# mLSTM recurrence: the denominators' square moves to ScalarE, and their floored value becomes a 129th column of the squares

## The chip, the cores and the metric

The kernel runs on the 8 cores of one Trainium2 chip. Each core computes one element of the batch by itself; the cores exchange nothing. The metric is device time in microseconds of the slowest core, as the median of several runs. In the profile the engines of a core are PE (TensorE: matmuls into PSUM, its weight loads shown as PEld), DVE (VectorE), ACT (ScalarE), POOL (GpSimd, which also issues DMAs) and SP (which only issues DMAs).

## The reference, cut to what matters

The program is a whole decoder layer: a normalised input, a projection, attention with forgetting gates on eight heads, a chunkwise mLSTM on four heads of 128, an output projection, and a gated convolutional FFN. The change lies in the mLSTM and the normalisation of its heads:

```python
def step(carry, inp):
    C, n, m = carry
    ...
    qk = jnp.einsum('bhld,bhsd->bhls', qb, kb) * w_intra
    num = jnp.einsum('bhls,bhsd->bhld', qk, vb) + w_inter[..., None] * jnp.einsum('bhvd,bhld->bhlv', C, qb)
    den = jnp.sum(qk, axis=-1) + w_inter * jnp.einsum('bhd,bhld->bhl', n, qb)
    h = num / jnp.maximum(jnp.abs(den), jnp.exp(-m_row))[..., None]
    ...
m_hf = m_hf * lax.rsqrt(jnp.mean(m_hf * m_hf, axis=-1, keepdims=True) + EPS)
mlstm_o = (merge_heads(m_hf) * g_mlstm_head[l].astype(jnp.float32)).astype(x.dtype)
mlstm_o = jax.nn.sigmoid(mo) * mlstm_o
```

The division by the floored denominator and the normalisation over a head fold into one factor: with D the floored denominator, h times its inverse root mean square is num / sqrt(mean(num²) + EPS·D²). So the kernel needs for each row and head the mean of num², plus max(EPS·den², EPS·exp(-2m)), and of that sum the power -1/2.

## The kernel before, in words

Rows of the sequence lie on 128 partitions; the mLSTM runs in 16 chunks of 128 rows, all four heads side by side in the columns. Engines run their own queues in the order in which the code is written, and semaphores tie them together. There is no scheduler.

The mLSTM stage (`pool_m`, `pe_m`, `act_m`, `dve_m`) has two halves of eight chunks. A half first projects queries, keys and gates with their convolution; then comes its recurrence, a loop over its chunks. The two loops are called the first and the second loop here. For chunk c the engines do, each in this order:

- TensorE: the output matmuls of c (`ncol`, into PSUM bank 4 or 5 in turn, and the denominators `DEN`, four columns of bank 6), the state's matmuls (`dcol`, banks 6 and 7), scores and key transposes of c+1, the transpose `pe_yt` of Y of c-2, and the V projection of c+2 (`pe_v`). The output matmuls of c wait for Y of c-2, which is read out of the same bank, and for the state's bf16 copy of c-1.
- VectorE: `dve_state` (the new state `CT`, from PSUM and the decayed state `CD`), `dve_den` (a copy of the denominators), `dve_p` (P of c+1), `dve_y` (Y of c-1, four products out of PSUM), `dve_norm_m` (EPS·den² into `E2`, its maximum with the floor in `GE`, the row sum of the squares, and the addition of both into `RR`).
- ScalarE: `act_r` (logarithm and exponential that make the power -1/2 of `RR` of c-1), `act_sq` (the squares of num, `SQ4`), `act_cb` (the state's bf16 copy), `act_kt`, `act_ot` (the copy of a transposed Y of c-2) and `act_v` (copies out of PSUM).
- GpSimd: `pool_vw`, `pool_cd`, `pool_wk`, three products of 128x512 or 128x516 a chunk that scale V, the state and the mask, and in the first four chunks of the second loop two loads of output weights each.

At the end of the first loop the transpose of Y of the next to last chunk stands ahead of the second half's projections on TensorE. It waits for the copy (`act_ot`) of the transpose before it. After the second loop a barrier of all engines (`end_stage`) ends the stage.

Of the kernel before, what the change touches and what calls it, by code (L numbers as in the profile page):

```python
# [8 lines left out]
F32 = mybir.dt.float32  # L9
BF16 = mybir.dt.bfloat16  # L10
AF = mybir.ActivationFunctionType
ALU = mybir.AluOpType
# [5 lines left out]
EPS = 1e-6  # L18
# [19 lines left out]
def build_nc(debug_taps=False):  # L38
# [17 lines left out]
    pe, act, dve, pool, sp = nc.tensor, nc.scalar, nc.vector, nc.gpsimd, nc.sync  # L56
# [4 lines left out]
    with ExitStack() as st:  # L61

        def sem(name):
            return st.enter_context(nc.semaphore(name))

        def sbt(stack, name, F, dt):
            return stack.enter_context(nc.sbuf_tensor("sb_" + name, [128, F], dt))
# [5 lines left out]
        PS = [PSALL[:, i * 512:(i + 1) * 512] for i in range(8)]  # L73
# [73 lines left out]
        with ExitStack() as phB:  # L147
# [479 lines left out]
            with ExitStack() as ph:  # L627
# [8 lines left out]
                P = [sbt(ph, f"Pm{i}", 512, BF16) for i in range(2)]  # L636
                KT = [sbt(ph, f"KT{i}", 512, BF16) for i in range(2)]
                VW = [sbt(ph, f"VW{i}", 516, BF16) for i in range(2)]
                SQ4 = [sbt(ph, f"SQ4_{i}", 512, F32) for i in range(2)]
                Y = [sbt(ph, f"Ym{i}", 512, BF16) for i in range(2)]  # L640
                CT = sbt(ph, "CT", 516, F32)
                CD = sbt(ph, "CDm", 516, F32)
# [4 lines left out]
                MB = sbt(ph, "MB", 68, F32)  # L647
                GARG = sbt(ph, "GARG", 256, F32)
                GE = sbt(ph, "GE", 256, F32)
                SSQ = sbt(ph, "SSQ", 64, F32)  # L650
                E2 = sbt(ph, "E2m", 64, F32)
                DN = sbt(ph, "DNm", 4, F32)
                RR = sbt(ph, "RRm", 64, F32)
                WG, DECAY, FLOOR, WGN = 0, 64, 128, 192

# [20 lines left out]
                s_pv = sem("pe_pv")  # L676
                s_dl = sem("pe_delta")
                s_cd = sem("pool_cdec")
                s_ct = sem("dve_ct")
                s_cb2 = sem("act_cb")  # L680
                s_sqm = sem("act_sqm")
                s_ssq = sem("dve_ssq")
                s_dn = sem("dve_den")
                s_e2 = sem("dve_e2")
                s_tt = sem("dve_tt")
                s_rr = sem("act_rr")
# [10 lines left out]
                def h129(ap):  # L697
                    return ap.rearrange("p (h l) -> p h l", h=4)
# [7 lines left out]
                DEN = PS[6][:, 384:388]  # L706
# [4 lines left out]
                def h4(ap):  # L711
                    return ap.rearrange("p (h l) -> p h l", h=4)
# [201 lines left out]
                def act_conv(n):  # L914
                    p, ch = n % 2, n % 8
                    act.wait_ge(s_mps, n + 1)
                    if n >= 3:
                        act.wait_ge(s_qk, n - 2)
                    if n < 8:
                        act.activation(TAILS[:, ch * 3:(ch + 1) * 3], PSALL[:, 1024 * p + 1021: 1024 * p + 1024], AF.Copy)  # L920
                    act.activation(ACM[n % 3], PSALL[:, 1024 * p: 1024 * (p + 1)], AF.Identity,  # L921
                                   bias=smalls[:, C_MCB + ch: C_MCB + ch + 1],
                                   scale=smalls[:, C_MCW + ch * 4 + 3: C_MCW + ch * 4 + 4]).then_inc(s_macc, 1)
# [7 lines left out]
                def act_tanh(t):  # L931
                    act.wait_ge(s_mops, t + 1)
                    if t >= 2:
                        act.wait_ge(s_gp, t - 1)
                    act.activation(SIG[t % 2], PS[4 + t % 2], AF.Tanh, scale=0.5).then_inc(s_sig, 1)

                def act_v(c):
                    act.wait_ge(s_mvp, c + 1)
                    if c >= 3:
                        act.wait_ge(s_dl, c - 2)  # L940
                    act.activation(AP(V[c % 3], 516, 0, [[129, 4], [1, 128]]), h4(PS[0]), AF.Copy).then_inc(s_mv, 1)
# [5 lines left out]
                def act_sq(c):  # L947
                    act.wait_ge(s_pv, c + 1)
                    if c >= 2:
                        act.wait_ge(s_tt, c - 1)  # L950
                    act.activation(SQ4[c % 2][:], PS[4 + c % 2], AF.Square, scale=128.0 ** -0.5).then_inc(s_sqm, 1)

                def act_r(c):
                    act.wait_ge(s_tt, c + 1)
# [4 lines left out]
                def act_ot(c):  # L959
                    act.wait_ge(s_ytp, c + 1)  # L960
                    act.activation(AP(OT, 16384, 4 * 2048 + c * 128, [[2048, 4], [1, 128]]),
                                   h4(PS[3].bitcast(BF16)[:, 0:512]), AF.Copy).then_inc(s_ot, 1)

                def act_m():
                    for half in range(2):
                        c0 = half * 8
                        for i8 in range(8):
                            act_conv(c0 + i8)
                            if half == 1 and i8 == 0:
                                act_ot(7)  # L970
                            if i8:
                                act_tanh(c0 + i8 - 1)
                                act_silu(c0 + i8 - 1)
                        act_tanh(c0 + 7)
                        act_v(c0)
                        act_v(c0 + 1)
                        act_silu(c0 + 7)
                        if half == 0:
                            act.wait_ge(s_gcd, 13)
                            act.activation(GE[:, 0:64], GARG[:, 0:64], AF.Exp, bias=kcol[:, 1:2]).then_inc(s_gca, 1)  # L980
                            act.activation(GE[:, 64:128], GARG[:, 64:128], AF.Exp).then_inc(s_gca, 1)
                            act.activation(GE[:, 128:192], GARG[:, 128:192], AF.Exp, bias=kcol[:, 3:4], scale=2.0).then_inc(s_gca, 1)
                            act.activation(GE[:, 192:252], GARG[:, 192:252], AF.Exp, bias=kcol[:, 1:2]).then_inc(s_gca, 1)
                        act_kt(c0)
                        for c in range(c0, c0 + 8):
                            if c > c0:
                                act_r(c - 1)
                            act_sq(c)
                            if c < 15:
                                act_cb(c)  # L990
                            if c + 1 < c0 + 8:
                                act_kt(c + 1)
                            if c - 2 >= c0:
                                act_ot(c - 2)
                            if c + 2 < c0 + 8:
                                act_v(c + 2)
                        act_r(c0 + 7)
                        act_ot(c0 + 6)
                    act_ot(15)
# [47 lines left out]
                    dve.tensor_scalar(GARG[:, 128:192], GARG[:, 128:192], 50.0, None, ALU.min).then_inc(s_gcd, 1)  # L1047
                    dve.tensor_tensor(GARG[:, 192:252], AI[:, 0:60], MB[:, 8:68], ALU.subtract).then_inc(s_gcd, 1)

                def dve_den(c):  # L1050
                    dve.wait_ge(s_pv, c + 1)
                    if c >= 2:
                        dve.wait_ge(s_rr, 2 * (c - 1))
                    dve.tensor_copy(DN[:], DEN).then_inc(s_dn, 1)

                def dve_norm_m(c):
                    c4 = slice(c * 4, (c + 1) * 4)
                    dve.wait_ge(s_dn, c + 1)
                    dve.scalar_tensor_tensor(E2[:, c4], DN[:], EPS, DN[:], ALU.mult, ALU.mult).then_inc(s_e2, 1)
                    dve.wait_ge(s_e2, 2 * c + 1)  # L1060
                    dve.tensor_tensor(E2[:, c4], E2[:, c4], GE[:, FLOOR + c * 4: FLOOR + c * 4 + 4], ALU.max).then_inc(s_e2, 1)
                    dve.wait_ge(s_sqm, c + 1)
                    dve.tensor_reduce(SSQ[:, c4], h4(SQ4[c % 2][:]), mybir.AxisListType.X, ALU.add).then_inc(s_ssq, 1)
                    dve.wait_ge(s_ssq, c + 1)
                    dve.wait_ge(s_e2, 2 * (c + 1))
                    dve.tensor_tensor(RR[:, c4], SSQ[:, c4], E2[:, c4], ALU.add).then_inc(s_tt, 1)

                def dve_state(c):
                    dve.wait_ge(s_dl, c + 1)
# [24 lines left out]
                def dve_m():  # L1094
                    for half in range(2):
                        c0 = half * 8
                        for i8 in range(8):
                            dve_taps(c0 + i8)
                            if half == 0:
                                if i8 == 0:  # L1100
                                    dve_g_a()
                                if i8 == 2:
                                    dve_g_b()
                                if i8 == 4:
                                    dve_g_c()
                        dve_p(c0)
                        for c in range(c0, c0 + 8):
                            if c < 15:
                                dve_state(c)
                            dve_den(c)  # L1110
                            if c + 1 < c0 + 8:
                                dve_p(c + 1)
                            if c > c0:
                                dve_y(c - 1)
                            dve_norm_m(c)
                        dve_y(c0 + 7)
# [380 lines left out]
```

## Time and profile before

| what | us |
|---|---|
| median of 3 runs (1059.52 to 1062.76) | 1060.59 |
| the profiled execution | 1055.56 |
| its span, first to last instruction of the slowest core (core 1) | 1054.0 |
| spans of the other cores | 1047.8 to 1052.2 |
| TensorE busy | 923.5 (88%) |
| VectorE busy | 684.9 (65%) |
| ScalarE busy | 527.6 (50%) |
| GpSimd busy | 297.8 (28%) |

Busy shares are means over stages that have different limits. The two loops lie between about 365 and 406 us and between 456 and 498 us on core 1. All rows below are of core 1. A timeline row gives the start and the time of one instruction, or of a run of equal ones (x4), then engine, line, operation, output and inputs; in brackets stands how long the engine stood idle before it, and what released it. A row that starts before the one ahead of it has ended shows that instructions overlap in the pipeline.

### The profile page before, as it was taken

To read this page: it belongs to the slowest core of one execution; us is meant where nothing else is said; L and a number is where in the kernel's file an instruction comes from. 1 tells how busy PE (TensorE), PEld (TensorE's weight loads), DVE (VectorE), ACT (ScalarE), POOL (GpSimd) and SP (SyncE) were. 2 spreads that over 40 slices of the span, in tenths; PEclk is the share of its full clock that TensorE was granted. 3 is DMA by queue.
4 is the path that set the end of the run, shared out by engine and by line. 5 is a ranking of instruction groups with operands and counts; after the bars stand their busy time and mean duration, and the time that the engine had idled before them with its cause. 6 is when DMAs were issued, how large, how long until landed. Compare 5 with 4: busy or idle time off the path is not lost.

```text
span 1054.0 us, 15846 instructions; the slowest of 8 cores (1047.8 to 1054.0 us)
## 1 busy us (share of the span) xinstructions
PE 923.5 (88%) x5237; PEld 442.9 (42%) x5237; DVE 684.9 (65%) x740; ACT 527.6 (50%) x849; POOL 297.8 (28%) x283
## 2 busy tenths in 40 slices
PE   0669998999689787975886799999999999999997
PEld 0224444554234353443343344444444444444443
DVE  6445637999577586867799477777777777222222
ACT  1135448999565564555688444445445445111111
POOL 5010011210003472473255245554433343100000
PEclk9779999999889898998999799999999999999999
DMA  9984018782504300122776145444322220242331
GB/s 181 186 208 88 2 19 131 110 132 30 1 11 108 53 2 11 31 43 40 238 212 210 30 80 80 80 73 79 60 41 40 40 35 7 90 146 103 120 120 60
DMA packets 40269, 87.75 MB, mean 83 GB/s; under 512 B 7840, under 2 KB 8096, under 8 KB 39936
## 3 DMA queue, kind: packets, MB, share of 16 engines
q0 software_dynamic: 21456, 41.59, 25.4%
q1 hardware_dynamic: 18736, 45.15, 14.2%
q8 instruction: 46, 0.75, 0.3%
q14 instruction: 31, 0.25, 0.1%
HBM read 111.12 MB, written 16.79 MB: 121 GB/s over the span
## 4 chain that ended last, share of the span: by engine, by line
PE 69%; DVE 9%; issue 8%; DMA 6%; ACT 4%; POOL 1%; SPq 1%; another core or an unknown queue 1%; DVEq 0%; ACTq 0%; POOLq 0%
PE ps L1304 29%; PE ps L1380 14%; PE ps L797 5%; PE ps L409 4%; PE ps L424 4%; PE ps L331 3%; DMA sb_wa<-wada 3%; PE ps L809 2%; PE ps L339 2%; DVE sb_BCE L607 2%; DMA sb_OT<-xT 2%; DVE sb_x1C L1245 2%; ACT sb_ptf L488 1%; DVE sb_Ym L1089 1%; PE ps L817 1%
## 5 line engine op out<-in xcount | busy, mean ns | idle before, releaser
L1304 PE MATMUL ps<-sb_BIGA,sb_AR 128*128 128x512 bf16 x1408 | 305.7, 380 | 0.0
L1337 DVE SCALAR_TENSOR_TENSOR sb_AR<-ps,sb_smalls,sb_AR 128x1024 f32<-128x1024 f32 (+2 forms) x176 | 225.7, 1283 | 87.6 <-ACT sb_AR L1313 77.4
L1304 PEld LDWEIGHTS ps<-sb_BIGA,sb_AR 128*128 128x128 bf16 x1408 | 138.2, 98 | 167.1 <-issue 2.1
L1313 ACT ACTIVATE sb_AR<-ps,sb_smalls 128x1024 f32<-128x1024 f32 x88 | 106.0, 1204 | 158.8 <-PE ps L1304 158.8
L1380 PE MATMUL ps<-sb_wd,sb_G 128*128 128x512 bf16 x704 | 152.1, 379 | 0.0
L488 ACT ACTIVATE sb_ptf<-ps 128x512 bf16<-128x512 f32 (+1 forms) x288 | 136.4, 738 | 16.5 <-PE ps L409 9.8
L607 DVE RECIPROCAL sb_BCE<-ps 64x512 f32<-64x512 f32 x32 | 107.4, 3355 | 32.4 <-DMA sb_KZ<-sb_BCE 17.8
L1291 POOL TENSOR_TENSOR sb_G<-sb_AR 128x2048 bf16<-128x2048 f32 x22 | 99.7, 4532 | 71.8 <-DVE sb_AR L1337 71.8
L409 PE MATMUL ps<-sb_AR,sb_KZ 128*128 128x512 bf16 (+1 forms) x320 | 109.8, 355 | 9.3 <-ACT sb_ptf L488 8.1
L424 PE MATMUL ps<-sb_ptf,sb_VA 128*128 128x512 bf16 (+1 forms) x320 | 108.5, 356 | 3.4 <-DVE sb_OT L609 2.6
L1380 PEld LDWEIGHTS ps<-sb_wd,sb_G 128*128 128x128 bf16 x704 | 68.9, 98 | 83.1
L1416 DVE SCALAR_TENSOR_TENSOR sb_BIGA<-ps,sb_ssE,sb_BCE 128x1024 f32<-128x1024 f32 x16 | 20.5, 1284 | 109.8 <-ACT sb_ssE L1409 109.8
L1404 ACT ACTIVATE sb_BIGA<-ps 128x1024 bf16<-128x1024 f32 x16 | 16.4, 1023 | 122.4 <-PE ps L1380 122.4
L1015 DVE SCALAR_TENSOR_TENSOR sb_WOR<-ps,sb_smalls,sb_WOR 128x1023 f32<-128x1023 f32 (+2 forms) x48 | 61.5, 1281 | 23.3 <-ACT sb_WOR L921 19.8
L797 PE MATMUL ps<-sb_BIGA,sb_FW 128*128 128x512 bf16 x256 | 61.6, 396 | 7.0 <-DVEq L112 4.8
L331 PE MATMUL ps<-sb_BIGA,sb_FW 128*128 128x512 bf16 x256 | 58.8, 387 | 2.2 <-DVE sb_BIGA L497 2.2
L1207 PE MATMUL ps<-sb_WOR,sb_OT 128*128 128x512 bf16 x256 | 59.6, 389 | 1.0 <-ACTq L112 1.0
L1138 POOL DMA_DIRECT2D sb_AR<-wup x44 | 24.7, 562 | 110.9 <-PE ps L1304 110.9
L1171 POOL TENSOR_TENSOR sb_hbC<-sb_h0C,sb_BC 128x1024 bf16<-128x1024 f32 x16 | 37.6, 2349 | 61.4 <-DVE sb_h0C L1255 60.1
L409 PEld LDWEIGHTS ps<-sb_AR,sb_KZ 128*128 128x128 bf16 x320 | 31.4, 98 | 42.7 <-issue 28.5
L424 PEld LDWEIGHTS ps<-sb_ptf,sb_VA 128*128 128x128 bf16 x320 | 31.5, 99 | 27.9 <-issue 7.6
L797 PEld LDWEIGHTS ps<-sb_BIGA,sb_FW 128*128 128x128 bf16 x256 | 25.4, 101 | 39.7 <-issue 12.8
(169 smaller groups left out, 1124.1 us busy)
## 6 DMA issues: line engine op xcount, KB each, us to landing
sb_AR<-wup POOLq DMA_DIRECT2D x44, 256.0 KB, 3.8
sb_wa<-wada POOLq DMA_DIRECT2D x36, 256.0 KB, 4.9
sb_OT<-xT SPq DMA_DIRECT2D x4, 2048.0 KB, 17.9
sb_xtC<-x SPq DMA_DIRECT2D x16, 512.0 KB, 5.5
x1s<-sb_x1C SPq DMA_DIRECT2D x16, 512.0 KB, 5.7
sb_BIGA<-x1s SPq DMA_DIRECT2D x16, 512.0 KB, 4.3
out<-sb_BIGA SPq DMA_DIRECT2D x16, 512.0 KB, 2.9
sb_FW<-wfm POOLq DMA_DIRECT2D x24, 256.0 KB, 6.3
```

What stands on the lines that cost most here:

```text
L331: i = pe.matmul(bank, W[ch][:, kc * 128:(kc + 1) * 128], hblk(kc, blk), start=(kc == 0), stop=(kc == 7))
L409: i = pe.matmul(scores(g)[:, off:off + nq], KZ[:, h * 2048 + j * 128: h * 2048 + (j + 1) * 128], QZ[:, h * 2048 + q_first + q0: h * 2048 + ...
L424: i = pe.matmul(PS[4 + b % 3][:, q0:q0 + nq], v_ones(h, j), PT[g % 5][:, off:off + nq], start=(j == 0), stop=last, skip_group_check=True)
L488: act.activation(PT[g % 5][:, 0:width(g)], scores(g)[:, 0:width(g)], AF.Exp).then_inc(s_exp, 1)
L607: dve.reciprocal(RD[b % 2][p0:p0 + 64, :], ob[64 - p0:128 - p0, :]).then_inc(s_rd, 1)
L797: i = pe.matmul(PS[2 * p + b2], WM[n % 4][:, kc * 128:(kc + 1) * 128], hblk(kc, 2 * half + b2), start=(kc == 0), stop=(kc == 7))
L1015: dve.scalar_tensor_tensor(acc[:, k:1024], PSALL[:, base: base + 1024 - k], wcol, acc[:, k:1024], ALU.mult, ALU.add).then_inc(s_mtap, 1)
L1291: pool.tensor_tensor(G[:, i * 2048:(i + 1) * 2048], ACC[(2 * i) % 3][:, 0:2048], ACC[(2 * i + 1) % 3][:, 0:2048], ALU.mult).then_inc(s_gg, 1)
L1304: ii = pe.matmul(PS[4 * (w % 2) + blk], W[w % 4][:, kc * 128:(kc + 1) * 128], hblk(kc, blk), start=(kc == 0), stop=(kc == 7))
L1313: act.activation(ACC[w % 3][:, hf * 1024:(hf + 1) * 1024], PSALL[:, o + hf * 1024: o + (hf + 1) * 1024], AF.Identity, bias=smalls[:, C_FCB ...
L1337: dve.scalar_tensor_tensor(ACC[w % 3][:, lo:hi], PSALL[:, o + lo - sh: o + hi - sh], smalls[:, C_FCW + ch * 3 + tap: C_FCW + ch * 3 + tap ...
L1380: ii = pe.matmul(PS[2 * (t % 4) + hf], G[:, kc * 2048 + t * 128: kc * 2048 + (t + 1) * 128], WD[:, kc * 1024 + hf * 512: kc * 1024 + (hf + ...
```

## The change

ScalarE squares the denominators itself, out of PSUM, in a new function `act_den` that stands between `act_sq` and `act_cb`. It waits for the state addition of the chunk, which reads the same PSUM bank; only the last chunk has none. VectorE loses `dve_den`, the square and the last addition. The tile of squares gets 129 columns a head; the maximum with the floor is written into the 129th, and one row sum over 129 columns gives `RR`.

```diff
-                SQ4 = [sbt(ph, f"SQ4_{i}", 512, F32) for i in range(2)]
+                SQ4 = [sbt(ph, f"SQ4_{i}", 516, F32) for i in range(2)]
...
-                    act.activation(SQ4[c % 2][:], PS[4 + c % 2], AF.Square, scale=128.0 ** -0.5).then_inc(s_sqm, 1)
+                    act.activation(h129(SQ4[c % 2][:])[:, :, 0:128], h4(PS[4 + c % 2]), AF.Square, scale=128.0 ** -0.5).then_inc(s_sqm, 1)
+
+                def act_den(c):
+                    if c < 15:
+                        act.wait_ge(s_ct, c + 1)
+                    act.activation(E2[:, c * 4:(c + 1) * 4], DEN, AF.Square, scale=EPS ** 0.5).then_inc(s_dn, 1)
...
                             act_sq(c)
+                            act_den(c)
                             if c < 15:
                                 act_cb(c)
...
-                def dve_den(c):
-                    dve.wait_ge(s_pv, c + 1)
-                    if c >= 2:
-                        dve.wait_ge(s_rr, 2 * (c - 1))
-                    dve.tensor_copy(DN[:], DEN).then_inc(s_dn, 1)
-
                 def dve_norm_m(c):
                     c4 = slice(c * 4, (c + 1) * 4)
                     dve.wait_ge(s_dn, c + 1)
-                    dve.scalar_tensor_tensor(E2[:, c4], DN[:], EPS, DN[:], ALU.mult, ALU.mult).then_inc(s_e2, 1)
-                    dve.wait_ge(s_e2, 2 * c + 1)
-                    dve.tensor_tensor(E2[:, c4], E2[:, c4], GE[:, FLOOR + c * 4: FLOOR + c * 4 + 4], ALU.max).then_inc(s_e2, 1)
+                    dve.tensor_tensor(h129(SQ4[c % 2][:])[:, :, 128], E2[:, c4], GE[:, FLOOR + c * 4: FLOOR + c * 4 + 4],
+                                      ALU.max).then_inc(s_e2, 1)
                     dve.wait_ge(s_sqm, c + 1)
-                    dve.tensor_reduce(SSQ[:, c4], h4(SQ4[c % 2][:]), mybir.AxisListType.X, ALU.add).then_inc(s_ssq, 1)
-                    dve.wait_ge(s_ssq, c + 1)
-                    dve.wait_ge(s_e2, 2 * (c + 1))
-                    dve.tensor_tensor(RR[:, c4], SSQ[:, c4], E2[:, c4], ALU.add).then_inc(s_tt, 1)
+                    dve.wait_ge(s_e2, c + 1)
+                    dve.tensor_reduce(RR[:, c4], h129(SQ4[c % 2][:]), mybir.AxisListType.X, ALU.add).then_inc(s_tt, 1)
...
-                            dve_den(c)
                             if c + 1 < c0 + 8:
                                 dve_p(c + 1)
```

VectorE's queue for one chunk inside the first loop, before the change (CT is the state, DN the denominators, Pm the P product, Ym is Y):

```order
L1073 TENSOR_TENSOR sb_CT<-sb_CDm,ps 128x516
L1054 COPY sb_DNm<-ps 128x4
L1081 TENSOR_TENSOR sb_Pm<-ps,sb_WK 128x512
L1089 SCALAR_TENSOR_TENSOR sb_Ym<-ps,sb_RRm,sb_GP 128x128 x4
L1059 SCALAR_TENSOR_TENSOR sb_E2m<-sb_DNm 128x4
L1061 TENSOR_TENSOR sb_E2m<-sb_E2m,sb_GE 128x4
L1063 TENSOR_REDUCE sb_SSQ<-sb_SQ_0 128x4
L1066 TENSOR_TENSOR sb_RRm<-sb_SSQ,sb_E2m 128x4
```

The same chunk of VectorE's queue after it:

```order
L1067 TENSOR_TENSOR sb_CT<-sb_CDm,ps 128x516
L1075 TENSOR_TENSOR sb_Pm<-ps,sb_WK 128x512
L1083 SCALAR_TENSOR_TENSOR sb_Ym<-ps,sb_RRm,sb_GP 128x128 x4
L1056 TENSOR_TENSOR sb_SQ_0<-sb_E2m,sb_GE 128x4
L1060 TENSOR_REDUCE sb_RRm<-sb_SQ_0 128x4
```

Eight rows became five; of the small ones only the maximum is left, and the row sum writes RR.

ScalarE's queue at the second chunk of the first loop, before (RR is the factor, CBm the state's bf16 copy, Vm is V):

```order
L955 ACTIVATE sb_RRm<-sb_RRm 128x4
L957 ACTIVATE sb_RRm<-sb_RRm 128x4
L951 ACTIVATE sb_SQ_1<-ps 128x512
L945 ACTIVATE sb_CBm<-sb_CT 128x516
L1005 ACTIVATE sb_KT<-ps 128x512
L941 ACTIVATE sb_Vm<-ps 128x4x128
```

The same place of ScalarE's queue after it:

```order
L957 ACTIVATE sb_RRm<-sb_RRm 128x4
L959 ACTIVATE sb_RRm<-sb_RRm 128x4
L948 ACTIVATE sb_SQ_1<-ps 128x4x128
L953 ACTIVATE sb_E2m<-ps 128x4
L942 ACTIVATE sb_CBm<-sb_CT 128x516
L1008 ACTIVATE sb_KT<-ps 128x512
L938 ACTIVATE sb_Vm<-ps 128x4x128
```

One row came in, the square of the denominators (L953), between the squares of num and the state's bf16 copy.

## Rows read from the trace of the kernel before

**Rows 1.** VectorE's timeline, first loop: start us, duration us, engine, line, operation, tiles [idle].

```profile
374.71 0.69 DVE L1073 TENSOR_TENSOR sb_CT<-sb_CDm,ps 128x516 f32<-128x516 f32 x1 [1.40 <-PE ps L882]
...
388.49 0.69 DVE L1073 TENSOR_TENSOR sb_CT<-sb_CDm,ps 128x516 f32<-128x516 f32 x1
389.09 0.15 DVE L1054 COPY sb_DNm<-ps 128x4 f32<-128x4 f32 x1
389.17 0.68 DVE L1081 TENSOR_TENSOR sb_Pm<-ps,sb_WK 128x512 bf16<-128x512 f32 x1
389.76 1.12 DVE L1089 SCALAR_TENSOR_TENSOR sb_Ym<-ps,sb_RRm,sb_GP 128x128 bf16<-128x128 f32 x4
390.80 0.59 DVE L1059 SCALAR_TENSOR_TENSOR sb_E2m<-sb_DNm 128x4 f32<-128x4 f32 x1
391.49 0.16 DVE L1061 TENSOR_TENSOR sb_E2m<-sb_E2m,sb_GE 128x4 f32<-128x4 f32 x1
391.60 0.69 DVE L1063 TENSOR_REDUCE sb_SSQ<-sb_SQ 128x4 f32<-128x512 f32 x1
392.46 0.35 DVE L1066 TENSOR_TENSOR sb_RRm<-sb_SSQ,sb_E2m 128x4 f32<-128x4 f32 x1 [0.17 <-DVE sb_SSQ L1063]
...
398.39 1.11 DVE L1089 SCALAR_TENSOR_TENSOR sb_Ym<-ps,sb_RRm,sb_GP 128x128 bf16<-128x128 f32 x4
...
401.27 0.69 DVE L1073 TENSOR_TENSOR sb_CT<-sb_CDm,ps 128x516 f32<-128x516 f32 x1 [0.47 <-PE ps L882]
```

**Rows 2.** GpSimd's timeline, first loop, in the same columns.

```profile
390.33 1.04 POOL L774 TENSOR_TENSOR sb_WK<-sb_cf,sb_GE 128x512 f32<-128x512 f32 x1
```

**Rows 3.** VectorE's timeline, second loop.

```profile
466.24 1.13 DVE L1089 SCALAR_TENSOR_TENSOR sb_Ym<-ps,sb_RRm,sb_GP 128x128 bf16<-128x128 f32 x4 [0.30 <-ACT sb_RRm L957]
...
469.55 0.68 DVE L1073 TENSOR_TENSOR sb_CT<-sb_CDm,ps 128x516 f32<-128x516 f32 x1
...
473.50 1.08 DVE L1066 TENSOR_TENSOR sb_RRm<-sb_SSQ,sb_E2m 128x4 f32<-128x4 f32 x1 [0.17 <-DVE sb_SSQ L1063]
...
485.12 1.11 DVE L1089 SCALAR_TENSOR_TENSOR sb_Ym<-ps,sb_RRm,sb_GP 128x128 bf16<-128x128 f32 x4
...
488.15 0.69 DVE L1073 TENSOR_TENSOR sb_CT<-sb_CDm,ps 128x516 f32<-128x516 f32 x1 [0.19 <-PE ps L882]
...
492.69 1.13 DVE L1089 SCALAR_TENSOR_TENSOR sb_Ym<-ps,sb_RRm,sb_GP 128x128 bf16<-128x128 f32 x4 [0.53 <-ACT sb_RRm L957]
...
495.95 1.13 DVE L1089 SCALAR_TENSOR_TENSOR sb_Ym<-ps,sb_RRm,sb_GP 128x128 bf16<-128x128 f32 x4 [0.83 <-ACT sb_RRm L957]
```

**Rows 4.** TensorE's timeline, both loops.

```profile
369.81 3.62 PE L817 MATMUL ps<-sb_FW,sb_BIGA 128*128 128x512 bf16 x8
...
391.35 0.22 PE L872 MATMUL ps<-sb_Vm,sb_Pm 128*128 128x128 bf16 x1 [0.75 <-DVE sb_Ym L1089]
...
392.91 1.89 PE L817 MATMUL ps<-sb_FW,sb_BIGA 128*128 128x512 bf16 x8
...
399.96 0.22 PE L872 MATMUL ps<-sb_Vm,sb_Pm 128*128 128x128 bf16 x1 [2.62 <-DVE sb_Ym L1089]
...
486.85 0.22 PE L872 MATMUL ps<-sb_Vm,sb_Pm 128*128 128x128 bf16 x1 [1.08 <-DVE sb_Ym L1089]
```

**Rows 5.** ScalarE's timeline, both loops.

```profile
389.45 0.63 ACT L945 ACTIVATE sb_CBm<-sb_CT 128x516 bf16<-128x516 f32 x1
...
392.90 0.21 ACT L955 ACTIVATE sb_RRm<-sb_RRm 128x4 f32<-128x4 f32 x1 [1.36 <-DVE sb_RRm L1066]
...
491.94 0.20 ACT L955 ACTIVATE sb_RRm<-sb_RRm 128x4 f32<-128x4 f32 x1 [1.29 <-DVE sb_RRm L1066]
492.24 0.20 ACT L957 ACTIVATE sb_RRm<-sb_RRm 128x4 f32<-128x4 f32 x1
```

**Rows 6.** ScalarE's groups by line: count, busy us, mean ns, idle before.

```profile
L920 ACT ACTIVATE sb_tails<-ps 128x3 f32<-128x3 f32 x8 | 1.4, 174 | 24.7 <-PE ps L797 24.7
```

**Rows 7.** Core 1's windows: length, each engine's busy us, granted clock, DMA share, GB/s.

```profile
366.00:374.00 8.00, 6.50 (x51) 4.32 (x52) 4.39 (x8) 2.19 (x4) 6.36 (x7) 0.52 0.00 0
```

More of the change, by code:

```diff
@@ L649, in build_nc @@
                 GE = sbt(ph, "GE", 256, F32)
-                SSQ = sbt(ph, "SSQ", 64, F32)
                 E2 = sbt(ph, "E2m", 64, F32)
-                DN = sbt(ph, "DNm", 4, F32)
                 RR = sbt(ph, "RRm", 64, F32)
@@ L681, in build_nc @@
                 s_sqm = sem("act_sqm")
-                s_ssq = sem("dve_ssq")
-                s_dn = sem("dve_den")
+                s_dn = sem("act_den")
                 s_e2 = sem("dve_e2")
```

## The prediction, made before the changed kernel ran

> **What bounds the kernel now.** The view of all cores comes first: the eight spans lie within 0.6%, so the slowest core can stand for all. The change touches only the two loops over eight chunks each of the mLSTM recurrence, so I read those stretches in the timeline, engine by engine, and took nothing from the shares of the whole span. In the first loop VectorE's state additions of chunks 1 and 7 start at 374.71 and 401.27 us [rows 1]: 26.56 us for six chunks, 4.43 each. One chunk on VectorE reads [rows 1]: state addition at 388.49, copy of the denominators 389.09, P product 389.17, four Y products 389.76 to 390.88, then the norm: square of the denominators (0.59), maximum, row sum (0.69), addition. Hardly a gap lies between them: VectorE's own queue is the bound. Two other things show there. The square of 128x4 numbers takes 0.59 us and ends at 391.39, when GpSimd's weights, begun at 390.33 for 1.04 us, end (391.37) [rows 1, 2]. In the second loop the little addition takes 1.08 us in the same way [rows 3]. A small VectorE instruction with both inputs in SBUF stands still while GpSimd computes. The row sum (one SBUF input) and the products out of PSUM keep their 0.69 and 0.68.
>
> The second loop, run beside the loads of the output weights, is slower: state additions of chunks 10 and 14 at 469.55 and 488.15 [rows 3], 4.65 each.
>
> What would be late next is a path through TensorE. The matmuls of chunk c+1 write the bank out of which Y(c-1) is read, so they wait for Y(c-1); the state addition of c+1 waits for them. Where VectorE had to wait for it, this path is bare: Y ends at 398.39 + 1.11 = 399.50, the matmuls start at 399.96, the state addition at 401.27 [rows 1, 4]. That is 0.46 + 1.31. In another chunk it is 486.23, 486.85, 488.15, so 0.62 + 1.30 [rows 3, 4]. Over eleven steady chunks the first piece is 0.45 to 0.62, 0.50 in the mean.
>
> **Part by part.**
>
> *Gone from VectorE* in each of 16 chunks: the copy (0.08 from its start to the next), the square, the addition. *Left*: maximum and row sum. The norm behind Y's end was 391.39 + 0.10 + 0.11 + 0.69 + 0.17 + 0.35 (the square's end, maximum, row sum, wait, addition, [rows 1]), to 392.81, 1.93 behind 390.88. Now the maximum waits for the same GpSimd instruction (391.38), then 0.10 and the row sum's 0.69: 392.17, 1.29 behind. That is 0.64 less, but TensorE's path needs 0.50 + 1.30 = 1.80 from Y's end to the state addition. So it takes the bound over, and only the difference is gained. The new chunk: state to P 0.60, P to Y 0.60, Y 1.12, path 1.80, in sum **4.12 us** (0.60 from 388.49 to 389.09 and again from 389.17 to 389.76).
>
> *First loop*: six chunks, 26.56 - 6 x 4.12 = 1.84 us.
>
> *Second loop*: Y(8) waits for ScalarE's scale (idle 0.30 before 466.24, [rows 3]), which the change leaves where it is; it ends at 467.37. The state addition of chunk 10 then comes at 469.17 and not at 469.55: 0.38. From there four chunks: 18.60 - 4 x 4.12 = 2.12. Together 2.50.
>
> *End of the second loop*, where the norm itself is the path: from the state addition at 488.15 to the end of the last Y, 495.95 + 1.13 = 497.08, is 8.93 [rows 3]. New, counted from that addition: Y(13) ends at 2.32; maximum and row sum end at 3.19 (0.08 + 0.10 + 0.69); 0.15 to ScalarE's logarithm (now it starts 0.09 behind the addition's end, 392.81 to 392.90); 0.30 to the exponential and 0.20 for it; 0.25 to Y(14) at 4.09, which ends at 5.21 [rows 3, 5]. The same once more: 0.87 + 0.15 + 0.30 + 0.20 + 0.25 gives Y(15) at 6.98, its end at 8.10. Gain 0.83.
>
> *Added to ScalarE*: a square of 128x4 numbers out of PSUM, the nearest row being its copy of 128x3 out of PSUM, 174 ns [rows 6]; the other end is the logarithm of 128x4 at 0.20 [rows 5]. It stands ahead of the state's bf16 copy and takes over its wait for the state addition; behind it are queued that copy, the KT, OT and V copies. I take 0.10 for what it pushes them. The copy begins at 389.45 and ends at 390.08, TensorE takes it at 391.35 (Y's end 390.88 + 0.47), so 1.27 are free; ScalarE then stands idle for 1.36 before the logarithm [rows 5]. So it costs nothing within a loop. Without that cover, at 0.10 for 15 chunks, it would be 1.5. It counts at one place: the last transpose of the first loop waits for an OT copy that stands behind the state copy of chunk 7, so the next projections start 0.10 later against it. The maximum needs this square at the end of Y, over 1 us after it is done.
>
> The wider squares tile (129 a head) costs the row sum 4 more elements, under 0.01. GpSimd, the transfers and TensorE's order stay as they are.
>
> *One rule against the change.* ScalarE idles 1.36 us a chunk while VectorE's queue is full [rows 1, 5]. The Trainium skill, "ScalarE: Activation LUTs", Rules for kernel authors, says to put multiplications on VectorE, since ScalarE is the slower of the two. The rows agree on one instruction (VectorE's copy is 0.15, ScalarE's 0.174), but 16 x 0.02 = 0.4 us by that rule falls on the idle engine, and the time would be 1055.9 at worst instead of 1055.5.
>
> *Sum*: 1.84 - 0.10 + 2.50 + 0.83 = **5.07 us**. What follows (projections, output projection, FFN) starts by that much earlier on every core. The profiled execution is 1055.56 us with a span of 1054.0; it would be 1050.5 and 1048.9. The median of the runs, 1060.59, lies 5.03 above the profiled one, and I take the gain from it: **1055.5 us**.
>
> *Bounds of the sum.* With 0.62 + 1.30 throughout, the chunk is 4.24 and the gain 1.74 less 0.12 x 6 plus 2.50 less 0.12 x 5 plus 0.83, that is 3.75: 1056.8. With 0.45 + 1.30 it is 5.07 + 11 x 0.05 = 5.6: 1055.0.
>
> **Rivals.**
>
> *GpSimd's instructions hold VectorE in every chunk.* The remaining maximum still has two SBUF inputs. If chunks get shorter while GpSimd keeps its pace, the maximum may come just after a 1.04 us instruction has begun: 2.32 + 1.04 + 0.10 + 0.69 + 0.12 = 4.27 a chunk, and VectorE stays the bound. Over ten chunks that takes back 1.5: 1057.0. For it: the second loop, where the addition already met a full instruction. Against it: after a state addition GpSimd does two instructions, whose end lies near 2.9 behind it, while Y ends at 2.32. Beside this, the Trainium skill, "SBUF — State Buffer", Who interferes with whom, says that such a tensor_tensor contends with a GpSimd instruction that reads SBUF, and a row sum never; by that rule two of three such instructions vanish here and one stays. The trace agrees (391.39 against 391.37).
>
> *TensorE loses its clock in a stretch or two.* Between 366 and 374 us its granted clock was 0.52, that is 1.2 GHz for nearly all of it, after TensorE had waited for the first P product, and eight V matmuls took 3.62 us against 1.89 in mid-loop [rows 4, 7]: 1.73 a stretch. The exits of both loops have such pauses. Two more such stretches leave 1.6 of the gain: 1059.0.
>
> *Slower.* The same thing inside a loop makes TensorE the bound. From one set of chunk matmuls to the end of V, TensorE works 3.45 us at full clock (391.35 to 392.91 + 1.89, [rows 4]); with V at 3.62 and the rest stretched alike it is about 6.4, so each such chunk costs 2.3 us over 4.12. From the third chunk on the gain is gone, with four it is 4.1 slower: 1064.7. For it: the first chunk of a loop ran so. Against it: TensorE's pause before each chunk's matmuls shrinks, from 0.75 there to 4.12 - 3.45 = 0.67, so it has less rest than in the loops that ran at full clock.
>
> *The change doesn't shorten anything*, because TensorE's path is the bound already: true of single chunks (401.27), not of 4.65 us a chunk in the second loop; and the end gains without it. It is contained in the lower bound above.
>
> **How the numbers follow.** Forecast 0.68, held maximum 0.13, lost clock in a stretch or two 0.14, slower 0.05. About 0.3%, 3.2 us, is what a measurement of this kernel can tell from no change. The forecast with its bounds clears that nine times in ten (the runs before spread over 3.2 us themselves), the held maximum (3.6 gained) six in ten: faster 0.61 + 0.08 = 0.69; slower 0.05; the rest 0.26 within it. The range goes from 1055.0 less 2.0 for the runs' own spread to just short of the lost stretches, 1052.9 to 1058.8.
>
> **What would show it.** In the first loop state additions 4.1 to 4.2 us apart, VectorE idle 0.3 to 0.5 us before each, released by TensorE's state matmuls. In the second loop the same from chunk 10 on; the last Y ends 8.1 us after the last state addition. ScalarE's new square at 0.17 to 0.20 us, and no wait of TensorE for the bf16 copy. Wrong would be: the maximum at 1 us in each chunk (held), V matmuls of 3.6 us in mid-loop (clock), or a chunk of 4.4 us with VectorE still full.

## The result, and the profile after

The changed kernel takes **1054.71 us** (median of 4 runs) against 1060.32 for the kernel before (4 runs). One of the four, at 1074.62 us, ran in a slower state, with a lower clock on two cores; the other three took 1052.96 to 1056.22 us, and the ratio rests on them. It is 0.995, with a 95% interval of 0.9932 to 0.9968: 5.3 us faster, between 3.4 and 7.2. The forecast was 1055.5 us, 5.07 us faster, with a range of 1052.9 to 1058.8.

The page of the profiled execution (core 5, the slowest) begins:

```profile
span 1054.7 us, 15767 instructions; the slowest of 8 cores (1044.9 to 1054.7 us)
## 1 busy us (share of the span) xinstructions
PE 928.5 (88%) x5237; PEld 444.9 (42%) x5237; DVE 675.1 (64%) x692; ACT 530.9 (50%) x865; POOL 297.9 (28%) x283
```

Against core 1 before, VectorE lost 48 instructions and 9.8 us of work, ScalarE gained 16 and 3.3 us. But this profiled execution (1056.22 us) is no shorter than the one before (1055.56 us). The reason lies ahead of the change. Core 5 is the slowest, and it reaches its first state addition at 373.13 us; the other cores arrive between 365.63 and 369.94, those of the kernel before between 363.11 and 369.33. The stages up to there are the same code in both. So I measure from fixed points inside the loops, on all eight cores, and read core 1 as in the rows of before. From the start of the second state addition to the end of the last Y, core 1 took 122.37 us before and takes 117.56 after: **4.81 us** gained. The median over the eight cores falls from 122.35 to 118.15, by 4.20; most of the difference lies in the projection between the loops, which takes about 1 us more on some cores than on others, before as after.

VectorE's timeline of core 1 after (start us, duration us, engine, line, operation, tiles, idle time before it):

```profile
377.47 0.69 DVE L1067 TENSOR_TENSOR sb_CT<-sb_CDm,ps 128x516 f32<-128x516 f32 x1 [0.40 <-PE ps L879]
378.08 0.68 DVE L1075 TENSOR_TENSOR sb_Pm<-ps,sb_WK 128x512 bf16<-128x512 f32 x1
378.68 1.12 DVE L1083 SCALAR_TENSOR_TENSOR sb_Ym<-ps,sb_RRm,sb_GP 128x128 bf16<-128x128 f32 x4
379.71 0.66 DVE L1056 TENSOR_TENSOR sb_SQ<-sb_E2m,sb_GE 128x4 f32<-128x4 f32 x1
380.47 0.69 DVE L1060 TENSOR_REDUCE sb_RRm<-sb_SQ 128x4 f32<-128x516 f32 x1
381.65 0.69 DVE L1067 TENSOR_TENSOR sb_CT<-sb_CDm,ps 128x516 f32<-128x516 f32 x1 [0.48 <-PE ps L879]
...
386.10 0.69 DVE L1067 TENSOR_TENSOR sb_CT<-sb_CDm,ps 128x516 f32<-128x516 f32 x1 [0.75 <-PE ps L879]
...
482.95 0.69 DVE L1067 TENSOR_TENSOR sb_CT<-sb_CDm,ps 128x516 f32<-128x516 f32 x1 [0.55 <-PE ps L879]
...
486.98 1.13 DVE L1083 SCALAR_TENSOR_TENSOR sb_Ym<-ps,sb_RRm,sb_GP 128x128 bf16<-128x128 f32 x4 [0.83 <-PE ps L823]
...
489.80 1.13 DVE L1083 SCALAR_TENSOR_TENSOR sb_Ym<-ps,sb_RRm,sb_GP 128x128 bf16<-128x128 f32 x4 [0.83 <-ACT sb_RRm L959]
```

In [rows 1, 3] the state addition in mid-loop followed the norm's addition almost without a gap. Now VectorE stands idle for 0.35 to 0.55 us before it (once 0.75, see the last section), and TensorE's state matmuls (L879) release it. TensorE's timeline shows what they waited for:

```profile
380.35 0.22 PE L869 MATMUL ps<-sb_Vm,sb_Pm 128*128 128x128 bf16 x1 [0.72 <-DVE sb_Ym L1083]
...
381.01 0.40 PE L879 MATMUL ps<-sb_VW,sb_KT 128*128 128x129 bf16 x4
...
381.91 1.89 PE L814 MATMUL ps<-sb_FW,sb_BIGA 128*128 128x512 bf16 x8
```

Y ends at 379.80, the matmuls start at 380.35, the state addition at 381.65: 0.55 + 1.30, the path of [rows 1, 4]. The V matmuls keep their 1.89 us. GpSimd's timeline explains the one small VectorE instruction that is left, the maximum:

```profile
379.31 1.04 POOL L771 TENSOR_TENSOR sb_WK<-sb_cf,sb_GE 128x512 f32<-128x512 f32 x1
```

It ends at 380.35, the maximum at 379.71 + 0.66 = 380.37: held, as the square was in [rows 1, 2]. It goes so on all cores: of their 128 maxima, the 96 that began while a GpSimd product ran all ended 0.02 to 0.03 us behind its end, and the other 32 took 0.15 to 0.16 us. On ScalarE the new square takes 0.17 us, and the next instruction starts 0.08 after it:

```profile
382.44 0.17 ACT L953 ACTIVATE sb_E2m<-ps 128x4 f32<-128x4 f32 x1
382.52 0.63 ACT L942 ACTIVATE sb_CBm<-sb_CT 128x516 bf16<-128x516 f32 x1
...
385.44 0.20 ACT L957 ACTIVATE sb_RRm<-sb_RRm 128x4 f32<-128x4 f32 x1 [0.82 <-DVE sb_RRm L1060]
```

Windows over the steady part of both loops (length; busy us and count of PE, PEld, DVE, ACT, POOL; granted clock; DMA share; GB/s):

```profile
374.00:398.00 24.00, 17.74 (x219) 12.04 (x217) 20.43 (x48) 17.25 (x45) 16.67 (x17) 1.00 0.01 2
466.00:483.00 17.00, 14.14 (x170) 9.45 (x168) 14.47 (x33) 12.52 (x33) 14.15 (x16) 1.00 0.57 96
```

VectorE is busy 85% of each window (20.43 of 24.00, 14.47 of 17.00), and TensorE keeps its granted clock of 1.00, 2.4 GHz, throughout both.

### The profile page after: what moved, and what is told of

It reads as the page before. It is cut to its first block, busy times and chain, and to the rows that moved or that the text cites. A ratio compares the mean times of both kernels' runs of the same rounds, so it can differ in the third digit from the quotient of the medians.

```text
span 1054.7 us, 15767 instructions; the slowest of 8 cores (1044.9 to 1054.7 us)
## 1 busy us (share of the span) xinstructions
PE 928.5 (88%) x5237; PEld 444.9 (42%) x5237; DVE 675.1 (64%) x692; ACT 530.9 (50%) x865; POOL 297.9 (28%) x283
## 4 chain that ended last, share of the span: by engine, by line
PE 71%; DVE 8%; issue 7%; DMA 6%; ACT 4%; POOL 1%; another core or an unknown queue 1%; SPq 1%; DVEq 0%; ACTq 0%; POOLq 0%
PE ps L1297 29%; PE ps L1373 14%; PE ps L794 5%; PE ps L409 4%; PE ps L424 4%; PE ps L331 3%; DMA sb_wa<-wada 3%; PE ps L806 2%; PE ps L339 2%; DMA sb_OT<-xT 2%; ACT sb_ptf L488 2%; DVE sb_BCE L607 2%; DVE sb_x1C L1238 2%; DVE sb_Ym L1083 1%; PE ps L814 1%
```

## The experiments

My theory: before, VectorE's queue set the pace of the loops; after, the path P, Y, output matmuls, state addition does. The rival: GpSimd, through the small VectorE instructions that stand still beside it, sets the pace in both. Four stretches are compared in all kernels, as medians of the eight cores: from the second to the eighth state addition of the first loop (chunk 1 to 7), from there to the first of the second loop (which holds a projection), from chunk 9 to 14, and from the addition of chunk 14 to the end of the last Y. All in us; the gain is the sum of the differences to before without the projection's column, in which the cores of one kernel lie up to 1.7 us apart (before 58.8 to 59.95, after 58.94 to 59.94, two cores of e8 at 66.4 and 67.2). The chunk from 8 to 9, 3.99 to 4.70 us in the ten kernels, is in no column; counting it would move no gain by more than 0.4. The ratio is of whole times, to executions of the kernel before that were run together with the kernel in the row; their median was 1060.32 us beside the changed kernel, 1057.86 beside e1 to e4, and 1059.59 beside e5 to e9.

| kernel | 1 to 7 | 7 to 8 | 9 to 14 | end | gain | ratio to before, 95% |
|---|---|---|---|---|---|---|
| before | 26.59 | 59.01 | 23.58 | 8.92 | | |
| after | 25.05 | 59.41 | 21.24 | 7.98 | 4.8 | 0.995 (0.9932 to 0.9968) |
| e1, square only | 26.02 | 58.89 | 23.73 | 8.25 | 1.1 | 0.9983 (0.9969 to 0.9997) |
| e2, one sum only | 25.96 | 58.90 | 21.67 | 8.71 | 2.8 | 0.995 (0.993 to 0.9969) |
| e3, no floor | 24.69 | 59.09 | 21.24 | 7.44 | 5.7 | 0.9944 (0.9928 to 0.996) |
| e4, P ahead | 22.68 | 58.95 | 20.63 | 7.37 | 8.4 | 0.9922 (0.9902 to 0.9942) |
| e5, before, P ahead | 27.73 | 59.31 | 23.60 | 8.31 | -0.5 | 1.0029 (1.0015 to 1.0043) |
| e7, filler | 25.43 | 59.34 | 21.44 | 7.98 | 4.2 | 0.9945 (0.9926 to 0.9965) |
| e8, P ahead, loads spread | 22.71 | 59.00 | 19.80 | 7.37 | 9.2 | 0.9914 (0.989 to 0.9937) |
| e9, e1 with GpSimd's order changed | 24.69 | 59.10 | 21.59 | 8.25 | 4.6 | 0.9935 (0.9918 to 0.9953) |

### The two halves of the change apart

**e1** keeps ScalarE's square, but not the 129th column: the maximum goes back into `E2`, and VectorE adds the two parts again. Against the changed kernel:

```diff
...
-                    dve.tensor_tensor(h129(SQ4[c % 2][:])[:, :, 128], E2[:, c4], GE[:, FLOOR + c * 4: FLOOR + c * 4 + 4],
+                    dve.tensor_tensor(E2[:, c4], E2[:, c4], GE[:, FLOOR + c * 4: FLOOR + c * 4 + 4],
                                       ALU.max).then_inc(s_e2, 1)
...
+                    dve.tensor_reduce(SSQ[:, c4], h129(SQ4[c % 2][:])[:, :, 0:128], mybir.AxisListType.X, ALU.add).then_inc(s_ssq, 1)
+                    dve.wait_ge(s_ssq, c + 1)
                     dve.wait_ge(s_e2, c + 1)
-                    dve.tensor_reduce(RR[:, c4], h129(SQ4[c % 2][:]), mybir.AxisListType.X, ALU.add).then_inc(s_tt, 1)
+                    dve.tensor_tensor(RR[:, c4], SSQ[:, c4], E2[:, c4], ALU.add).then_inc(s_tt, 1)
```

> One part of the change alone: ScalarE squares the denominators, the addition stays a separate VectorE instruction. Theory (after the change TensorE's path Y, output matmuls, state matmuls, state addition is the bound, 4.12 us a chunk): the norm then ends 1.29 + 0.17 + 0.16 = 1.62 us behind Y, or later where GpSimd holds the addition; chunks of 4.15 to 4.3 us, the end of the second loop 8.3 to 8.6 us, so 3 to 4 us faster than before, most of the whole change's 4.8 in the loops. Rival (VectorE's queue stays the bound and the gain is the work taken away): this part takes away only 0.19 us a chunk, under 3 us, and the gains of the two parts add up to that of the whole.

**e2** is the other half: copy and square of the denominators stay on VectorE, the maximum goes into the 129th column. Against the changed kernel:

```diff
...
-                            act_den(c)
...
+                    dve.scalar_tensor_tensor(E2[:, c4], DN[:], EPS, DN[:], ALU.mult, ALU.mult).then_inc(s_e2, 1)
+                    dve.wait_ge(s_e2, 2 * c + 1)
...
                                 dve_state(c)
+                            dve_den(c)
```

> The other part alone: VectorE still copies and squares the denominators; the maximum goes into column 129 and one row sum gives both. Theory: the norm ends 0.51 + 0.10 + 0.16 + 0.10 + 0.69 = 1.56 us behind Y, under the path's 1.80, so the path is the bound here too, with the copy's 0.08 on it: 4.2 us a chunk, end of the second loop about 8.5, some 3.3 us faster than before; with the other part more than the whole's 4.8. Rival (work taken away counts): 0.5 us a chunk, and the parts add up to the whole.

In these stretches the halves gain 1.1 and 2.8 us, the whole 4.8: they add to less than the whole. That fits neither text: the theory had them add to more than the whole, the rival to just the whole, and e1 was to gain 3 to 4. The whole times can't settle it: e2 alone comes out as fast as the whole change (0.995 both), partly because the code behind its loops, which is the same, took 555.8 us there against 557.0 before. With the square alone the first loop gains 0.6 and chunks 9 to 14 nothing, although copy and square are gone from VectorE. Its timeline, core 1, shows why:

```profile
385.26 0.87 DVE L1064 TENSOR_TENSOR sb_RRm<-sb_SSQ,sb_E2m 128x4 f32<-128x4 f32 x1 [0.17 <-DVE sb_SSQ L1061]
386.06 0.68 DVE L1071 TENSOR_TENSOR sb_CT<-sb_CDm,ps 128x516 f32<-128x516 f32 x1
...
470.90 1.38 DVE L1064 TENSOR_TENSOR sb_RRm<-sb_SSQ,sb_E2m 128x4 f32<-128x4 f32 x1 [0.17 <-DVE sb_SSQ L1061]
472.21 0.68 DVE L1071 TENSOR_TENSOR sb_CT<-sb_CDm,ps 128x516 f32<-128x516 f32 x1
```

and GpSimd's beside it:

```profile
385.07 1.05 POOL L767 TENSOR_TENSOR sb_VW<-sb_Vm,sb_GE 128x516 bf16<-128x516 bf16 x1 [0.59 <-ACT sb_Vm L940]
...
470.06 1.12 POOL L754 DMA_DIRECT2D sb_WOR<-wout  x2
471.19 1.07 POOL L767 TENSOR_TENSOR sb_VW<-sb_Vm,sb_GE 128x516 bf16<-128x516 bf16 x1
```

The addition ends at 386.13 and 472.28, GpSimd's scaling of V at 386.12 and 472.26, and the state addition follows at once: chunks of 4.45 and 4.96 us. What the copy and the square gave back, the addition lost again. The second of the two began at 470.90, while GpSimd still issued loads, 0.29 us before the scaling of V, and yet ended with it. Without the addition VectorE waits for TensorE again, as a chunk of e2 on core 1 shows:

```profile
384.18 0.49 DVE L1059 SCALAR_TENSOR_TENSOR sb_E2m<-sb_DNm 128x4 f32<-128x4 f32 x1
384.77 0.17 DVE L1061 TENSOR_TENSOR sb_SQ<-sb_E2m,sb_GE 128x4 f32<-128x4 f32 x1
385.04 0.69 DVE L1064 TENSOR_REDUCE sb_RRm<-sb_SQ 128x4 f32<-128x516 f32 x1
386.03 0.69 DVE L1071 TENSOR_TENSOR sb_CT<-sb_CDm,ps 128x516 f32<-128x516 f32 x1 [0.30 <-PE ps L882]
```

Most chunks of e2 are 4.16 to 4.32 us in both loops, though VectorE has two instructions more than in the changed kernel. The end of the second loop is the other way round: 8.25 with the square moved, 8.71 with the one sum.

**e9** puts that reading to the test: the work of e1, to the instruction, but GpSimd scales the state before V.

```diff
                             if c + 1 < min(15, c0 + 8):
-                                pool_vw(c + 1)
                                 pool_cd(c + 1)
+                                pool_vw(c + 1)
```

> The run with the denominators on ScalarE but a separate addition, and now GpSimd scales the state before V in each chunk instead of after it; every engine does the same work. Theory (the addition, with two inputs in SBUF, stood behind GpSimd's V scaling, which began just before it): GpSimd's three instructions now run from 0.8 to 3.9 us behind the state addition without a gap, VectorE's addition waits at most to their end, and the chunks fall from 4.45 (first loop) and 4.96 (second) to 4.1 to 4.3. Rival (the addition costs what it costs, wherever GpSimd stands): unchanged.

VectorE's timeline of e9, core 1:

```profile
380.86 0.23 DVE L1064 TENSOR_TENSOR sb_RRm<-sb_SSQ,sb_E2m 128x4 f32<-128x4 f32 x1 [0.17 <-DVE sb_SSQ L1061]
381.37 0.69 DVE L1071 TENSOR_TENSOR sb_CT<-sb_CDm,ps 128x516 f32<-128x516 f32 x1 [0.28 <-PE ps L881]
```

GpSimd's:

```profile
379.02 1.05 POOL L767 TENSOR_TENSOR sb_VW<-sb_Vm,sb_GE 128x516 bf16<-128x516 bf16 x1
380.03 1.04 POOL L773 TENSOR_TENSOR sb_WK<-sb_cf,sb_GE 128x512 f32<-128x512 f32 x1
```

The V scaling ends 0.79 us before the addition starts. What runs beside that is the mask, and it ends 0.21 later: the addition takes 0.23 us, and in the first loop five of six chunks are 4.09 to 4.13 us (one 4.19). The gain is 4.6 us, nearly the whole, with an addition and its wait more on VectorE than in the changed kernel. So what kept the gain of e1 small was the place of the addition beside GpSimd, not its work. In chunks 9 to 14 taking the addition out of GpSimd's way is most of the change's gain (e2 alone 1.9 of 2.3 us); in the first loop neither half alone gets more than 0.6 of 1.5.

### Is it TensorE's path now, or the held maximum?

**e3** leaves the floor out: ScalarE writes its square straight into the 129th column, and VectorE has no maximum and so no small instruction left with two inputs in SBUF.

```diff
-                    act.activation(E2[:, c * 4:(c + 1) * 4], DEN, AF.Square, scale=EPS ** 0.5).then_inc(s_dn, 1)
+                    act.activation(h129(SQ4[c % 2][:])[:, :, 128], DEN, AF.Square, scale=EPS ** 0.5).then_inc(s_dn, 1)
...
-                    dve.tensor_tensor(h129(SQ4[c % 2][:])[:, :, 128], E2[:, c4], GE[:, FLOOR + c * 4: FLOOR + c * 4 + 4],
-                                      ALU.max).then_inc(s_e2, 1)
...
-                    dve.wait_ge(s_e2, c + 1)
```

> The changed kernel without the floor: ScalarE writes the squared denominators straight into column 129, so VectorE's maximum (held by GpSimd to 0.66 us) is gone. It leaves out the floor of the denominators. Theory: the path through TensorE is the bound, so the chunks stay at 4.1 us and VectorE idles 0.76 us longer before each state addition; only the end of the second loop gains, 2 x 0.26, to about 7.5 us. Rival (GpSimd's hold on the maximum is what is left to gain): 0.5 us a chunk, 3.6 us a chunk, 5 us in all.

VectorE's timeline of e3, core 1:

```profile
380.39 1.12 DVE L1080 SCALAR_TENSOR_TENSOR sb_Ym<-ps,sb_RRm,sb_GP 128x128 bf16<-128x128 f32 x4
381.42 0.68 DVE L1057 TENSOR_REDUCE sb_RRm<-sb_SQ 128x4 f32<-128x516 f32 x1
383.27 0.69 DVE L1064 TENSOR_TENSOR sb_CT<-sb_CDm,ps 128x516 f32<-128x516 f32 x1 [1.17 <-PE ps L879]
```

VectorE now waits 1.17 us here, and the chunk is still 4.09. Chunks 9 to 14 take 21.24 as with the maximum. The 0.35 us of the first loop is one chunk of 4.45 (see the last section). Apart from that chunk the held maximum costs nothing in the loops; the end, where the norm is the path, gains 0.54.

**e7** fills VectorE's gap instead: one more row sum behind the norm, into a tile that nobody reads.

```diff
                     dve.tensor_reduce(RR[:, c4], h129(SQ4[c % 2][:]), mybir.AxisListType.X, ALU.add).then_inc(s_tt, 1)
+                    dve.tensor_reduce(JUNK[:, c:c + 1], cf[:, 0:512], mybir.AxisListType.X, ALU.add)
```

> The changed kernel with an idle filler on VectorE behind each row sum: a row sum of 128x512 constants, 0.69 us long, 0.60 to the next start. Theory: VectorE idles 0.40 to 0.55 us before each state addition for TensorE's path, so the filler costs only what exceeds that, 0.1 to 0.2 us a chunk: chunks of 4.2 to 4.3 us, about 2 us in all. Rival (VectorE's queue is the bound after the change): the full 0.60 a chunk, 4.7 us a chunk, 7 us in all.

VectorE's timeline of e7, core 1:

```profile
379.44 0.69 DVE L1061 TENSOR_REDUCE sb_RRm<-sb_SQ 128x4 f32<-128x516 f32 x1
380.05 0.68 DVE L1062 TENSOR_REDUCE sb_JUNK<-sb_cf 128x1 f32<-128x512 f32 x1
380.64 0.68 DVE L1069 TENSOR_TENSOR sb_CT<-sb_CDm,ps 128x516 f32<-128x516 f32 x1
```

An instruction that takes 0.59 us from its start to the next one's lengthens the chunk by about 0.1 (mostly 4.19 to 4.25 against 4.09 to 4.25): some 0.5 us of the queue were free, and now none are. In all it costs 0.6 us, less than the 2 expected and far from the rival's 7.

**e4** shortens the path itself. P of chunk c+2 is made behind the norm of chunk c, in VectorE's wait, and TensorE makes its scores two chunks ahead; so P stands no longer between the state addition and Y.

```diff
+                            if c > c0 and c + 2 < c0 + 8:
+                                pe_s(c + 2)
                             if c + 1 < c0 + 8:
-                                pe_s(c + 1)
+                                if c == c0:
+                                    pe_s(c + 1)
...
-                            if c + 1 < c0 + 8:
+                            if c == c0:
                                 dve_p(c + 1)
...
                             dve_norm_m(c)
+                            if c + 2 < c0 + 8:
+                                dve_p(c + 2)
```

> The changed kernel with the P product (and its scores on TensorE) one chunk further ahead: it moves from between the state addition and Y to behind the row sum, where VectorE idles. Same work on every engine. Theory: the path is then 0.60 + 1.12 + 1.80 = 3.52 us, so 3.5 to 3.7 us a chunk in the first loop; in the second GpSimd's 4.19 us a chunk with two loads each holds the first chunks at 4.1 to 4.2, the rest 3.6; the end 0.6 less. In all 4 to 5 us faster than the changed kernel. Rival (VectorE's queue is the bound): no change, since VectorE does the same work.

VectorE's timeline of e4, core 1:

```profile
377.70 0.69 DVE L1065 TENSOR_REDUCE sb_RRm<-sb_SQ 128x4 f32<-128x516 f32 x1
378.75 0.69 DVE L1080 TENSOR_TENSOR sb_Pm<-ps,sb_WK 128x512 bf16<-128x512 f32 x1 [0.35 <-POOL sb_WK L771]
379.63 0.69 DVE L1072 TENSOR_TENSOR sb_CT<-sb_CDm,ps 128x516 f32<-128x516 f32 x1 [0.20 <-PE ps L879]
380.25 1.12 DVE L1088 SCALAR_TENSOR_TENSOR sb_Ym<-ps,sb_RRm,sb_GP 128x128 bf16<-128x128 f32 x4
```

Y starts 0.62 behind the state addition, where it was 1.21 (377.47 to 378.68). The six chunks of the first loop on core 1 are now 3.49 to 4.02 us, and the loops are 4.0 us shorter than in the changed kernel (median from the second state addition to the last Y 114.2 against 118.2). P now waits for GpSimd's mask. The whole time is **1049.07 us**, and all four runs (1047.85 to 1049.16) lie below every run of both kernels.

**e5** makes the same move in the kernel before; VectorE's part of the edit:

```diff
...
                             dve_den(c)
-                            if c + 1 < c0 + 8:
+                            if c == c0:
                                 dve_p(c + 1)
...
                             dve_norm_m(c)
+                            if c + 2 < c0 + 8:
+                                dve_p(c + 2)
```

> The kernel before (without the change) with the same move of the P product as in the run with P ahead. Theory: before the change VectorE's queue with its held small instructions is the bound, not TensorE's path; the move takes no work from it, so chunks stay at 4.2 to 4.4 us in the first loop and near 4.9 in the second; only the end gains the 0.60 that P no longer takes. Rival (TensorE's path was the bound before, too): 0.5 us a chunk as on the changed kernel, some 4 us in all.

It gains nothing there: it loses 0.5 us in the stretches of the table (the end gains its 0.6, the first loop loses 1.1) and 3.1 us (1.6 to 4.6) in the whole time. VectorE's timeline, core 1:

```profile
381.25 0.89 DVE L1066 TENSOR_TENSOR sb_E2m<-sb_E2m,sb_GE 128x4 f32<-128x4 f32 x1
382.07 0.67 DVE L1068 TENSOR_REDUCE sb_SSQ<-sb_SQ 128x4 f32<-128x512 f32 x1
382.92 0.93 DVE L1071 TENSOR_TENSOR sb_RRm<-sb_SSQ,sb_E2m 128x4 f32<-128x4 f32 x1 [0.17 <-DVE sb_SSQ L1068]
383.77 0.68 DVE L1086 TENSOR_TENSOR sb_Pm<-ps,sb_WK 128x512 bf16<-128x512 f32 x1
```

GpSimd's:

```profile
381.09 1.04 POOL L774 TENSOR_TENSOR sb_WK<-sb_cf,sb_GE 128x512 f32<-128x512 f32 x1
382.78 1.05 POOL L768 TENSOR_TENSOR sb_VW<-sb_Vm,sb_GE 128x516 bf16<-128x516 bf16 x1 [0.65 <-PE ps L882]
```

Maximum and addition are both held to the end of a GpSimd instruction (382.14 against 382.13, 383.85 against 383.83), and no gap is left on VectorE: chunks of 4.50 us and more but for the last of the first loop, longer than the 4.2 to 4.4 expected there. The same edit that is worth some 4 us in the loops after the change is worth less than nothing before it. The bound has moved from VectorE's queue to the path, as the theory says. The rival is half true of the kernel before, whose queue was full because of the held instructions; of the changed one it would have asked for shorter chunks in e3 and for no gain in e4.

**e8** adds to e4 that GpSimd issues one load of output weights in each chunk of the second loop, not two in each of the first four.

```diff
-                            if half == 1 and c - c0 < 4:
-                                for m in range(2 * (c - c0), 2 * (c - c0) + 2):
+                            if half == 1:
+                                m = c - c0
```

> The changed kernel with P ahead, and the eight loads of the output weights in the second loop spread one a chunk instead of two in the first four chunks. Theory: GpSimd then needs 3.14 + 0.56 = 3.7 us a chunk instead of 4.2, so the second loop falls from 4.1 to 4.4 towards 3.7 to 3.9 us a chunk, 1 to 2 us better than P ahead alone. Rival (the second loop's chunks are held by something else than GpSimd's issuing): no change.

Chunks 9 to 14 take 19.80 us, 0.8 less than in e4, a little under the 1 to 2 expected. In the whole time (1049.78 us) it can't be told from e4.

## Why the prediction was right, step by step

**The bound and what takes it over: right.** The forecast was a chunk of 4.12 us, released by TensorE's state matmuls after 0.3 to 0.5 us of idle VectorE. Without the one chunk of 4.45, the nine chunks of core 1 on which the sum rested are 4.09 to 4.25, 4.14 in the mean. e3, e4, e5 and e7 show it from four sides. That the whole time gained 5.3 us, so near the forecast's 5.07, is in part luck: its interval is 3.8 us wide, and the terms below miss in both directions.

**The terms**, each on core 1:

| step | forecast | measured |
|---|---|---|
| first loop, six chunks (26.56 to 25.05) | 1.84 | 1.51 |
| exit of the first loop | -0.10 | 0.07 |
| second loop, to chunk 10 (9.25 to 8.88) | 0.38 | 0.37 |
| four chunks to 14 (18.60 to 16.69) | 2.12 | 1.91 |
| end of the second loop (8.93 to 7.98) | 0.83 | 0.95 |
| sum | 5.07 | 4.81 |

The mis-sized terms are the first loop's, by 0.33, which is the one chunk of 4.45, and the four chunks of the second, by 0.21, where two of them have the longer first piece of the path (0.61 and 0.62 in place of 0.50). The exit's 0.10 did not show on core 1; with cores about 1 us apart in that stretch, before and after, it can't be told from nothing. The end was worked out link by link and holds: Y(14) was to start 4.09 behind the state addition and starts 4.03 behind it (482.95 to 486.98).

**The new square on ScalarE: right.** 0.17 us against 0.174 and 0.20 as ends, and no wait of TensorE for the bf16 copy.

**What the step "gone from VectorE" did not see.** It counted copy, square and addition as one sum that leaves the queue. e1 and e9 show that they are not alike: where the addition stays, held by GpSimd, it uses up again the time that the first two free. The total was right because all three went at once; taken to the halves, the same reckoning failed, since e1 was to gain 3 to 4 us and its stretches gained 1.1.

**The rivals.** The held maximum came true as a mechanism (0.66 to 0.70 us in mid-loop chunks, its end with GpSimd's) but not as a bound: the row sum ends 1.36 behind Y, the path needs 1.8, and e3 shows a price of nothing in the loops, apart from the one chunk of 4.45. TensorE's clock was 1.00 in both windows, and no V matmuls of 3.6 us appear in mid-loop; so neither the lost stretches nor the slower case happened. (The price of the slower case is a little low: 1.56 us of other matmuls, stretched like V by 3.62/1.89, make a chunk of 6.6 and not 6.4.) The Trainium skill, "ScalarE: Activation LUTs", Rules for kernel authors, puts multiplications on VectorE; e2, which leaves copy and square there, gains 2.8 us in the loops where the whole change gains 4.8, while a square on ScalarE takes 0.17 us and VectorE's copy 0.15.

**Behind the loops** the program takes 556.96 us before and 557.35 after (medians of the cores), so 0.4 of the gain is given back there, in code that the change doesn't touch. In the experiments this rest lies between 555.8 and 558.0. Nothing was tried on that; it stays open.

## What to carry to other kernels

Before counting what an edit takes off a full queue, write down the path that is late next, link by link, and count only the difference. Look at a small two-input VectorE instruction not by its size but by what GpSimd runs beside it: fusing it away (e2), or letting GpSimd do its instructions in another order (e9 against e1, one line swapped), was worth more in these loops than moving work to an idle engine (e1). The swap was tried on e1 only, not on the kernel before. And once the bound has moved, try again the edits that were worth nothing before: making P ahead gained nothing on the old kernel and 4 us in the loops of the new.

## What was not expected of the hardware

An addition of 128x4 numbers took 1.38 us, where a copy of the same size takes 0.15 and the maximum, with GpSimd's product just over, 0.16 [rows 1, 2]. In the rows of e1, e5 and e9 the small instruction ends within 0.02 us of GpSimd's product. Additions that start some 0.3 us before a product, while GpSimd issues loads, are not explained: in e1 most were held to the product's end, in e5 they took 0.16 us. Beside this, the Trainium skill, "SBUF — State Buffer", Who interferes with whom, says that a VectorE instruction with two SBUF inputs contends with a GpSimd instruction that reads SBUF, and that issue order, not shape, decides who blocks. The rows agree on the first (386.13 against 386.12); on the second, e2's maximum at 384.77 began 0.11 us ahead of GpSimd's product at 384.88 and took its 0.17. That GpSimd is held by VectorE no row shows: its three products take 1.04 to 1.07 us throughout the loops.

The fourth chunk of the first loop takes 4.45 us in the changed kernel: VectorE waits 0.75 us before the addition at 386.10, where 0.35 to 0.55 are usual, and the release is the same. It shows on all eight cores, in e7 a like one (4.55 among 4.19), and in e3 and e9 none. TensorE is on time there (core 1 after):

```profile
384.44 0.22 PE L869 MATMUL ps<-sb_Vm,sb_Pm 128*128 128x128 bf16 x1 [0.64 <-DVE sb_Ym L1083]
...
385.11 0.39 PE L879 MATMUL ps<-sb_VW,sb_KT 128*128 128x129 bf16 x4
```

The state matmuls start 0.67 us behind the first matmul, as in the chunk shown above (0.66), but the state addition starts 0.99 behind them where it was 0.64. So the delay lies between these matmuls and VectorE; what makes it stays open.
